# The inverse of the delta rule: its transpose by TensorE transposes instead of a second product per level

## The chip, the cores and the metric

The kernel runs on one core of one Trainium2 chip. The metric is the time of one execution on the device in microseconds, less is better.

## The reference

One inference step of a small decoder: two layers, 512 prompt tokens and 8 sample tokens, model width 1024. Each layer has a SwiGLU block, a mixer and another SwiGLU block. The mixer of the first layer is a retention, that of the second a gated delta rule with 8 heads of 128 by 128. Only the latter matters here:

```python
L = einsum('bnhid,bnhjd->bnhij', kc, kc) * exp(where(strict, diff, -inf)) * bc[..., :, None]
rhs = concatenate([vc * bc[..., None], kc * (bc * exp(b))[..., None]], axis=-1)
sol = triangular_solve(L + eye(c), rhs, left_side=True, lower=True, unit_diagonal=True)
P = einsum('bnhid,bnhjd->bnhij', qc, kc) * exp(where(causal, diff, -inf))
def step(S, xs):
    W = u_ - einsum('bhcd,bhde->bhce', wk_, S)
    o = einsum('bhcd,bhde->bhce', qd_, S) + einsum('bhij,bhje->bhie', p_, W)
    S = cd_[..., None, None] * S + einsum('bhcd,bhce->bhde', kd_, W)
```

with `diff[i, j] = b[i] - b[j]`, b the running sum of the log decays a in a chunk, and beta in bc. The sample tokens do the same with a chunk of one token: each has a state per head that is read, updated with the key times a weighed difference of value and read-out, and read with the query.

## The kernel before, in words

Everything is written for five engines by hand, each with its own list of instructions, and semaphores that count named steps. The lists of steps are `GDN_T` (TensorE), `GDN_V` (VectorE), `GDN_A` (ScalarE) and `GDN_P` (GpSimd). The order in a list is the order on the engine.

The delta rule runs for two groups g of four heads (GG = 4). For a group, TensorE first makes the projections (`unit`), the other engines the convolution and norms. Then come two pairs p of chunks of 128 tokens. The pair works in two sets of tiles, chain 0 in banks 4 to 7 and chain 1 in banks 0 to 3, so that one chunk's work covers the other's waits.

For each chunk c the kernel makes br, the running sums b[j] of every column spread to all rows. VectorE multiplies the triangle `ut` by the column of log decays (step aut, into t1), and TensorE multiplies by `ones`. From br comes `dd` on VectorE, from that the decays d1 (GpSimd and ScalarE) and d2, and from the product kk of the keys the matrix L (step L), its first level and `m` (m0). TensorE transposes m into `mt` through PSUM.

The inverse of I + L is built by doubling, in levels l = 1 to 6 (LV = 6), on blocks of 2**l rows. `m` holds the inverse so far and `mt` its transpose. A level has, for each chunk and each of four heads:

- t: the level's part of L (tile la or lb, masked by GpSimd, step l) with mt; ScalarE copies the odd blocks to t1 and, in a step z ahead of it, fills the even blocks with zeros.
- a: m with t1; VectorE subtracts the odd blocks from mt.
- b: t1 with m; VectorE subtracts the even blocks from m (not in the last level).

`four(bank, left, right, name)` is one product for four heads. In float32 each head's product is two instructions with a weight load each, so a four is eight instructions. A transpose of a head is one instruction.

The sample tokens are put between the levels by `sample_step`: r (level 1) reads the states with the keys, one column per product; VectorE makes the weights wa, wb, wc in `wt`; dg is a diagonal matrix of them per sample, which `wr` on TensorE multiplies by ones, so that each row holds the weights (levels 2 and 4); VectorE forms kw and adds it to the decayed state (se on GpSimd, sn on VectorE); os reads the new state with the query (levels 3 and 5), oz copies it out.

After the levels come u, wk, w, o, s: the solution, the outputs and the state S. Parts of the output projection (`first_half`) lie between them in the second pair.

Of the kernel before, what the change touches and what calls it, by code (L numbers as in the profile page):

```python
# [26 lines left out]
ALU = mybir.AluOpType  # L27
ACT = mybir.ActivationFunctionType


P = 128
# [65 lines left out]
def pairs(before, level, late, samples=None, early={}, norm={}):  # L97

    out = []
    for p in range(2):  # L100
        both = (2 * p, 2 * p + 1)
        extra = lambda at_: norm.get(at_, "").split() if p else []
        out += extra("start")
        for i, group in enumerate(before):
            for c in both:
                out += [f"{n}.{c}" for n in group.split()]
                out += extra(f"before{i}.{c}")
        for l in range(1, LV + 1):
            for group in level:
                if group == "a b" and l == LV:  # L110
                    out += extra("last level")
                for c in both:
                    out += [f"{n}{l}.{c}" for n in group.split() if not (l == LV and n in ("b", "z"))]
                    if group == "a b" and l in early and c % 2 == 0:
                        out += [f"os{GC * p + b}" for b in early[l]]
            if samples and l in samples:
                out += [f"{n}{p}" for n in samples[l][0].split()]
                out += [f"{n}{GC * p + b}" for b in samples[l][1] for n in samples[l][2].split()]
            out += extra(f"level{l}")
        for group in late:  # L120
            for c in both:
                for n in group.split():
                    out += [f"{n}.{c}"] + extra(f"{n}.{c}")
    return " ".join(out)


def each(n, *names):
# [25 lines left out]
                   + " ".join(f"bc{m}" for m in SPREAD_AFTER.get(n, [])) for n in range(16)),  # L153
    pairs(["br kt vt kk", "qk mt"], ["t", "a b"], ["u wk", "w o s"],
          early={3: (0,), 5: (2,)}, samples={1: ("r", (), ""), 2: ("", (0, 1), "wr"), 3: ("", (1,), "os"), 4: ("", (2, 3), "wr"), 5: ("", (3,), "os")},
# [3 lines left out]
    "uz s0", each(11, "ux", "ca", "cb", "cc", "cd"), "ri rh rl ux11 ca11 cb11 cc11 cd11", each(8, "dq"),  # L159
    pairs(["aut", "dd n2", "L l0 m0", "pt qd"], ["a b"], ["W S"],  # L160
          {1: ("wa wb wc", (0, 1), "dg"), 2: ("", (0, 1), "kw sn"), 3: ("", (0, 1, 2, 3), "oz"), 4: ("", (2, 3), "kw sn"),
           5: ("", (2, 3), "oz")},
          norm={"before1.2": "ssA", "level4": "rnA", "level5": "rhA rlA", "last level": "yA0 yA1", "level6": "yzA0 yzA1 loA0 loA1",
                "S.2": "xa0", "W.3": "xa1", "S.3": "xa2"}).replace("oz2 oz3", "dg2 dg3", 1).replace("oz6 oz7", "dg6 dg7", 1),
    "xa3 xa4 rnB rhB rlB xa5 xa6 yB0 yzB0 yB1 yzB1 xa7 loB0 yB2 yzB2 loB1 yB3 yzB3 loB2 loB3"]))
GDN_A = Steps(" ".join([
    "ctc", each(4, "si", "sq"), "si4 cse0 sq4 si5 sq5 si6 sq6 si7 sq7 si8 cse1 si9 rt si10 si11 cse2",
    pairs(["eb kb d1 kd vb", "d2", "mt"], ["z", "t"], ["u wk", "oc"],
          norm={"start": each(4, "sqA"), "before1.3": "sz rtA", "wk.2": "hiA0 hiA1"}),
# [57 lines left out]
def build(nc, a, outs):  # L227
    with ExitStack() as ctx:
# [468 lines left out]
        def _(pe):  # L697
# [238 lines left out]
            def gdn_body(ph, g):  # L936
# [77 lines left out]
                def first_half(n):  # L1014
# [9 lines left out]
                    did(m_, f"hu{n}")  # L1024

                v("dq7")
                act_("si11")
                def sample_step(p, l, step):
# [11 lines left out]
                    if l in (2, 4) and step == 2:  # L1040
                        for b in range(GC * p + l - 2, GC * p + l):
                            v(f"dg{b}")
                            did(nc.tensor.matmul(ps[:, 5 - 4 * (b % 2), :], ones[:], sq[:, b % 2, 0:GG * P], start=True, stop=True), f"wr{b}")  # L1043
                    if l in (3, 5) and step:
# [7 lines left out]
                for p in range(2):  # L1052
# [4 lines left out]
                    for c, bb, ch in both:  # L1057
                        at_ = slice(c * P, (c + 1) * P)
                        if p == 0 and c == 1:
                            unit(15)  # L1060
                            pe.wait_ge(acc_free, ph.unit0 + GDN_UNITS * g + 16)
                        v(f"aut.{c}")
                        did(nc.tensor.matmul(ps[:, bb, :], ones[:], ch["t1"][:].rearrange("p h n -> p (h n)"), start=True, stop=True), f"br.{c}")
                        for n, src, name in ((1, gk, "kt"), (2, gv, "vt")):
# [30 lines left out]
                    for l in range(1, LV + 1):  # L1095
                        for c, bb, ch in both:
                            pe.wait_ge(gdn_p, Q(f"l{l}.{c}", g))
                            if l == 1:
                                act_(f"mt.{c}")
                            else:  # L1100
                                v(f"a{l - 1}.{c}")
                                act_(f"t{l - 1}.{c}")
                            four(bb + 3, ch["lb" if l % 2 else "la"], ch["mt"], f"t{l}.{c}")
# [7 lines left out]
                        for c, bb, ch in both:  # L1111
                            act_(f"t{l}.{c}")
                            if l == 1:
                                v(f"dd.{c}")
                                act_(f"eb.{c}")
                            else:
                                v(f"b{l - 1}.{c}")
                            four(bb, ch["m"], ch["t1"], f"a{l}.{c}")
                            if l < LV:
                                four(bb + 2, ch["t1"], ch["m"], f"b{l}.{c}")  # L1120
                            sample_step(p, l, 1 + c % 2)
# [114 lines left out]
        def _(act):  # L1236
# [105 lines left out]
            def gdn_body(ph, g, last):  # L1342
# [50 lines left out]
                for p in range(2):  # L1393
# [41 lines left out]
                    for l in range(1, LV + 1):  # L1435
                        for c, bb, ch in both:
                            if l < LV:
                                t_(f"mt.{c}" if l == 1 else f"b{l - 1}.{c}")
                                none = levels[LV][:, P // 2:P // 2 + 2 ** l].rearrange("p (o j) -> p o j", o=1)
                                dst = blocks(flat(ch["t1"]), l, 0)  # L1440
                                nc.scalar.activation(dst, none.broadcast_to([P, dst.shape[1], 2 ** l]), ACT.Copy)\
                                    .then_inc(gdn_a, A.did(f"z{l}.{c}"))
                        for c, bb, ch in both:
                            t_(f"t{l}.{c}")
# [83 lines left out]
        def _(dve):  # L1528
# [252 lines left out]
            def gdn_body(ph, g, last):  # L1781
# [74 lines left out]
                def sample_step(p, l):  # L1856
# [13 lines left out]
                    if l in (2, 4):  # L1870
                        for b in range(first + l - 2, first + l):
                            t_(f"wr{b}")
                            did(tt(dg[b % 2], by_head(5 - 4 * (b % 2)), heads(gk[:, :, SEQ + b]), ALU.mult), f"kw{b}")
                            dve.wait_ge(gdn_p, Q(f"se{b}", g))
                            v(f"kw{b}")
                            did(tt(g_ring[:, b % RING], g_ring[:, b % RING], dg[b % 2], ALU.add), f"sn{b}")
                    if l in (3, 5):
                        for b in range(first + l - 3, first + l - 1):
                            t_(f"os{b}")
                            did(nc.vector.tensor_copy(gq[:, :, SEQ + b], ps[:, 5 - 4 * (b % 2), 0:GG]), f"oz{b}")  # L1880
                    if l in (1, 3):
                        if l == 3:
                            v(f"sn{first + 1}")
                        for b in range(first + l - 1, first + l + 1):
                            did(tt(dg[b % 2], every(ident[:]), heads(wt[:, :, b]), ALU.mult), f"dg{b}")

# [21 lines left out]
                for p in range(2):  # L1908
# [3 lines left out]
                    for c, bb, ch in both:  # L1912
                        if p:
                            t_(f"s.{c - 2}")
                            v(f"S.{c - 2}")
                        else:
                            dve.wait_ge(c_stored, 144 * (g + 1))
                            act_("cse2")
                        did(tt(ch["t1"][:], every(ut), heads(small[:, 5, c, h0:h0 + GG]), ALU.mult), f"aut.{c}")
                    for c, bb, ch in both:  # L1920
                        if p == 0 and c == 1:
                            gate_unit(3)
                        t_(f"br.{c}")
                        did(tt(ch["dd"][:], by_head(bb), hs(bcol, c), ALU.subtract), f"dd.{c}")
                        v(f"dd.{c}")
# [23 lines left out]
                    for l in range(1, LV + 1):  # L1949
# [5 lines left out]
                        for c, bb, ch in both:  # L1955
                            t_(f"a{l}.{c}")
                            act_(f"mt.{c}" if l == 1 else f"t{l}.{c}")
                            v(f"m0.{c}" if l == 1 else f"b{l - 1}.{c}")
                            mine = blocks(flat(ch["mt"]), l, 1)
                            did(tt(mine, mine, blocks(ps[:, bb, :], l, 1), ALU.subtract), f"a{l}.{c}")  # L1960
                            if l < LV:
                                t_(f"b{l}.{c}")
                                mine = blocks(flat(ch["m"]), l, 0)
                                did(tt(mine, mine, blocks(ps[:, bb + 2, :], l, 0), ALU.subtract), f"b{l}.{c}")
                        sample_step(p, l)
# [190 lines left out]
```

## Time and profile before

| | us |
|---|---|
| median of 3 runs (lowest, highest) | 2808.83 (2807.74, 2809.3) |
| the profiled execution, its time | 2808.29 |
| its span (first to last instruction) | 2806.6 |
| mean granted clock of TensorE over the span | 0.974 of 2.4 GHz |
| TensorE busy with products | 2652.6 (95%) |
| VectorE, ScalarE, GpSimd busy | 1304.8, 821.3, 305.5 |

The delta rule's stage lies from about 1790 to 2385 us of the span. Matmuls overlap and their ends are modelled, so for TensorE the distance between starts is what to read, or the loads of weights (PEld). A granted clock of 1.00 is 2.4 GHz and 0.50 is 1.2 GHz.

### The profile page before, as it was taken

How to read it: one execution, taken by the hardware profiler on the slowest of the kernel's cores; microseconds unless marked ns; L12 is line 12 of the kernel's file. 1: busy time of each engine (PE TensorE's matmuls, PEld its weight loads, DVE VectorE, ACT ScalarE, POOL GpSimd, SP SyncE). 2: the span in 40 equal slices, each digit the busy share in tenths (PEclk: the TensorE clock that was granted, in tenths of full speed). 3: DMA queues.
4: the chain of work that ended last, by engine and by line, in shares of the span. 5: the costliest groups of instructions: out<-in, count | busy, mean ns of one | idle time of the engine just before them, and what ended most of it. 6: DMA issues, size and time to landing. Idle time of an engine off the chain costs nothing.

```text
span 2806.6 us, 49074 instructions
## 1 busy us (share of the span) xinstructions
PE 2652.6 (95%) x20705; PEld 2538.2 (90%) x20705; DVE 1304.8 (46%) x1653; ACT 821.3 (29%) x1045; POOL 305.5 (11%) x307
## 2 busy tenths in 40 slices
PE   7999999999999999999999999898889889999997
PEld 6999998888888899999999999788788778999997
DVE  4444234646463644433344433565546645544323
ACT  3222222323232432222222222333423332322222
POOL 1000001202020200000100001003410343100000
PEclk9999999999999999999999999999999999999999
DMA  4332233515152433323433323220011200333231
GB/s 121 91 90 81 80 103 109 189 64 191 62 186 67 145 88 90 90 75 89 117 90 90 85 81 89 92 78 16 31 67 61 63 31 20 91 90 90 72 93 62
DMA packets 340962, 246.81 MB, mean 88 GB/s; under 512 B 9540, under 2 KB 322044, under 8 KB 340832
## 3 DMA queue, kind: packets, MB, share of 16 engines
q1 hardware_dynamic: 326480, 197.32, 23.9%
q0 software_dynamic: 14352, 47.58, 4.6%
q8 instruction: 103, 1.69, 0.2%
q14 instruction: 27, 0.22, 0.0%
HBM read 218.81 MB, written 26.05 MB: 87 GB/s over the span
## 4 chain that ended last, share of the span: by engine, by line
PE 83%; DVE 9%; ACT 4%; issue 4%; POOL 1%; DMA 0%; SPq 0%; DVEq 0%; POOLq 0%; ACTq 0%
PE ps L720 56%; PE ps L904 11%; PE ps L1092 6%; ACT wh L1242 1%; PE ps L802 1%; DVE cv L1832 1%; DVE wl L1532 1%; PE ps L757 1%; PE ps L1036 1%; PE ps L811 0%; PE ps L1043 0%; PE ps L823 0%; PE ps L1010 0%; PE ps L1048 0%; DVE xl L1538 0%
## 5 line engine op out<-in xcount | busy, mean ns | idle before, releaser
L1532 DVE TENSOR_TENSOR wl<-raw,wh 128x2048 fp32r<-128x2048 f32 (+1 forms) x204 | 427.5, 2095 | 344.0 <-ACT wh L1242 344.0
L720 PE MATMUL ps<-xh,wh 128*128 128x260 f32 x2816 | 569.6, 283 | 4.9 <-DVE gate L2059 4.4
L720 PE MATMUL ps<-xh,wl 128*128 128x260 f32 x2816 | 568.8, 284 | 0.0
L720 PE MATMUL ps<-xl,wh 128*128 128x260 f32 x2816 | 568.0, 283 | 0.0
L1242 ACT ACTIVATE wh<-raw 128x2048 fp32r<-128x2048 f32 (+1 forms) x204 | 354.5, 1738 | 348.4 <-PE ps L720 212.2
L720 PEld LDWEIGHTS ps<-xh,wh 128*128 128x128 f32 x2816 | 436.1, 189 | 6.5 <-issue 5.2
L720 PEld LDWEIGHTS ps<-xh,wl 128*128 128x128 f32 x2816 | 435.6, 189 | 0.0
L720 PEld LDWEIGHTS ps<-xl,wh 128*128 128x128 f32 x2816 | 434.4, 189 | 0.0
L720 PE MATMUL ps<-hh,wh 128*128 128x260 f32 x1408 | 287.7, 286 | 13.5 <-DVE hl L2064 13.5
L720 PE MATMUL ps<-hl,wh 128*128 128x260 f32 x1408 | 285.4, 284 | 0.0
L720 PE MATMUL ps<-hh,wl 128*128 128x260 f32 x1408 | 285.4, 284 | 0.0
L904 PE MATMUL ps<-xh,wh 128*128 128x260 f32 x1280 | 269.9, 293 | 3.9 <-DVE x L1697 3.0
L904 PE MATMUL ps<-xl,wh 128*128 128x260 f32 x1280 | 262.0, 287 | 0.0
L904 PE MATMUL ps<-xh,wl 128*128 128x260 f32 x1280 | 261.8, 287 | 0.0
L2059 DVE TENSOR_TENSOR up<-ps,rinv 128x520 f32<-128x520 f32 x88 | 61.6, 700 | 381.2 <-PE ps L720 381.2
L720 PEld LDWEIGHTS ps<-hh,wh 128*128 128x128 f32 x1408 | 219.8, 191 | 14.3 <-issue 14.3
L720 PEld LDWEIGHTS ps<-hl,wh 128*128 128x128 f32 x1408 | 220.3, 191 | 0.0
L720 PEld LDWEIGHTS ps<-hh,wl 128*128 128x128 f32 x1408 | 219.3, 190 | 0.0
L904 PEld LDWEIGHTS ps<-xh,wh 128*128 128x128 f32 x1280 | 203.1, 195 | 16.1 <-issue 11.2
L904 PEld LDWEIGHTS ps<-xl,wh 128*128 128x128 f32 x1280 | 203.1, 194 | 0.0
L904 PEld LDWEIGHTS ps<-xh,wl 128*128 128x128 f32 x1280 | 202.6, 194 | 0.0
L1500 ACT ACTIVATE hh<-up 128x520 f32 (+1 forms) x88 | 56.2, 639 | 467.6 <-DVE up L2062 467.6
(352 smaller groups left out, 3034.6 us busy)
## 6 DMA issues: line engine op xcount, KB each, us to landing
raw<-in_ffn_gu_dram SPq DMA_DIRECT2D x176, 512.0 KB, 4.9
raw<-in_ffn_down_dram SPq DMA_DIRECT2D x64, 384.0 KB, 3.5
raw<-in_ret_w_in_dram SPq DMA_DIRECT2D x48, 512.0 KB, 4.5
raw<-in_ffn_down_dram SPq DMA_DIRECT2D x64, 320.0 KB, 3.9
s_ring<-in_state_ret_dram POOLq DMA_DIRECT2D x32, 512.0 KB, 6.8
out_dram<-s_ring POOLq DMA_DIRECT2D x32, 512.0 KB, 3.1
raw<-in_gdn_w_in_dram SPq DMA_DIRECT2D x32, 512.0 KB, 4.6
raw<-in_ret_w_out_dram SPq DMA_DIRECT2D x16, 512.0 KB, 4.4
```

The source lines that it names most:

```text
L720: m_ = nc.tensor.matmul(ps[:, 2 * q + h, 0:HALF], w_, v[:, kt0 + t, h * HALF:(h + 1) * HALF], start=b_, stop=e_)
L757: m_ = nc.tensor.matmul(o, rk[:, t, jb * P:(jb + 1) * P], rq[:, t, jb * P:SEQ], start=t == 0, stop=t == 1)
L802: m_ = nc.tensor.matmul(ps[:, 4 + e, jb * P:SEQ], vtok[:, jb, e * P:(e + 1) * P], pt[:, off[jb]:off[jb] + SEQ - P * jb], start=jb == 0, st ...
L904: m_ = nc.tensor.matmul(ps[:, 2 * q + h, 0:HALF], w_, v[:, t, h * HALF:(h + 1) * HALF], start=t == 0 and n == 0, stop=t == KT - 1 and n == 2)
L1036: m_ = nc.tensor.matmul(ps[:, 1, h * GC + b % GC:h * GC + b % GC + 1], g_ring[:, b % RING, h, :], gk[:, h, SEQ + b:SEQ + b + 1], start=Tru ...
L1092: m_ = nc.tensor.matmul(ps[:, bank, h * P:(h + 1) * P], left[:, h, :], right[:, h, :], start=True, stop=True)
L1242: nc.scalar.activation(wh[:, s, 0:cols], raw[:, s, 0:cols], ACT.Copy).then_inc(w_high, 1)
L1500: nc.scalar.activation(hh[:, j, :], up[:], ACT.Copy).then_inc(h_high, 1)
L1532: nc.vector.tensor_tensor(wl[:, s, 0:cols], raw[:, s, 0:cols], wh[:, s, 0:cols].bitcast(F32), ALU.subtract).then_inc(w_low, 1)
L1832: did(nc.vector.scalar_tensor_tensor(c_, r_[:, j:j + C_LEN], w_(j), c_, ALU.mult, ALU.add), f"{name}{n}")
L2059: nc.vector.tensor_tensor(halves(t_[:]), pair(g), halves(rinv[:]), ALU.mult).then_inc(acc_free, 1)
```

## The change

The second product per level, b, goes. In its place, at the start of the next level, TensorE transposes mt (just brought up to date by a), and ScalarE copies the even blocks of the level before to m. The zeros (z) are no longer needed, and a streams only the odd blocks of t1 and writes only these, 64 of 128 columns.

br and wr are made by `rows_of`: for each head the weights are one column repeated 128 times and the streamed matrix is `ut` or the identity. The steps aut and dg go; the wait for the stored convolution rows moves from aut to the first dd.

```diff
@@ GDN_T @@
-    pairs(["br kt vt kk", "qk mt"], ["t", "a b"], ["u wk", "w o s"],
+    pairs(["br kt vt kk", "qk mt"], ["b t", "a"], ["u wk", "w o s"],
@@ GDN_V @@
-    pairs(["aut", "dd n2", "L l0 m0", "pt qd"], ["a b"], ["W S"],
-          {1: ("wa wb wc", (0, 1), "dg"), 2: ("", (0, 1), "kw sn"), 3: ("", (0, 1, 2, 3), "oz"), 4: ("", (2, 3), "kw sn"),
+    pairs(["dd n2", "L l0 m0", "pt qd"], ["a"], ["W S"],
+          {1: ("wa wb wc", (), ""), 2: ("", (0, 1), "kw sn"), 3: ("", (0, 1), "oz"), 4: ("", (2, 3), "kw sn"),
@@ GDN_A @@
-    pairs(["eb kb d1 kd vb", "d2", "mt"], ["z", "t"], ["u wk", "oc"],
+    pairs(["eb kb d1 kd vb", "d2", "mt"], ["b t"], ["u wk", "oc"],
@@ TensorE @@
+                def rows_of(bank, column, right, name):
+                    for h in range(GG):
+                        m_ = nc.tensor.matmul(ps[:, bank, h * P:(h + 1) * P], column(h).broadcast_to([P, P]), right, start=True, stop=True)
+                    did(m_, name)
...
-                            v(f"dg{b}")
-                            did(nc.tensor.matmul(ps[:, 5 - 4 * (b % 2), :], ones[:], sq[:, b % 2, 0:GG * P], start=True, stop=True), f"wr{b}")
+                            v(f"wc{p}" if l == 2 else f"oz{b - 2}")
+                            rows_of(5 - 4 * (b % 2), lambda h: wt[:, h, b:b + 1], ident[:], f"wr{b}")
...
-                        v(f"aut.{c}")
-                        did(nc.tensor.matmul(ps[:, bb, :], ones[:], ch["t1"][:].rearrange("p h n -> p (h n)"), start=True, stop=True), f"br.{c}")
+                        rows_of(bb, lambda h: small[:, 5, c, h0 + h:h0 + h + 1], ut, f"br.{c}")
...
                                 v(f"a{l - 1}.{c}")
+                                for h in range(GG):
+                                    m_ = nc.tensor.transpose(ps[:, bb + 2, h * P:(h + 1) * P], ch["mt"][:, h, :], ident[:])
+                                did(m_, f"b{l - 1}.{c}")
                                 act_(f"t{l - 1}.{c}")
                             four(bb + 3, ch["lb" if l % 2 else "la"], ch["mt"], f"t{l}.{c}")
...
-                                v(f"b{l - 1}.{c}")
-                            four(bb, ch["m"], ch["t1"], f"a{l}.{c}")
-                            if l < LV:
-                                four(bb + 2, ch["t1"], ch["m"], f"b{l}.{c}")
+                                act_(f"b{l - 1}.{c}")
+                            for h in range(GG):
+                                m_ = nc.tensor.matmul(blocks(ps[:, bb, h * P:(h + 1) * P], l, 1), ch["m"][:, h, :], blocks(ch["t1"][:, h, :], l, 1),
+                                                      start=True, stop=True)
+                            did(m_, f"a{l}.{c}")
@@ ScalarE @@
-                            if l < LV:
-                                t_(f"mt.{c}" if l == 1 else f"b{l - 1}.{c}")
-                                none = levels[LV][:, P // 2:P // 2 + 2 ** l].rearrange("p (o j) -> p o j", o=1)
-                                dst = blocks(flat(ch["t1"]), l, 0)
-                                nc.scalar.activation(dst, none.broadcast_to([P, dst.shape[1], 2 ** l]), ACT.Copy)\
-                                    .then_inc(gdn_a, A.did(f"z{l}.{c}"))
-                        for c, bb, ch in both:
+                            if l > 1:
+                                t_(f"b{l - 1}.{c}")
+                                nc.scalar.activation(blocks(flat(ch["m"]), l - 1, 0), blocks(ps[:, bb + 2, :], l - 1, 0), ACT.Copy)\
+                                    .then_inc(gdn_a, A.did(f"b{l - 1}.{c}"))
@@ VectorE @@
+                            if l == 4:
+                                v(f"sn{b - 2}")
                             did(tt(dg[b % 2], by_head(5 - 4 * (b % 2)), heads(gk[:, :, SEQ + b]), ALU.mult), f"kw{b}")
...
-                    if l in (1, 3):
-                        if l == 3:
-                            v(f"sn{first + 1}")
-                        for b in range(first + l - 1, first + l + 1):
-                            did(tt(dg[b % 2], every(ident[:]), heads(wt[:, :, b]), ALU.mult), f"dg{b}")
...
-                            dve.wait_ge(c_stored, 144 * (g + 1))
-                            act_("cse2")
-                        did(tt(ch["t1"][:], every(ut), heads(small[:, 5, c, h0:h0 + GG]), ALU.mult), f"aut.{c}")
...
+                        if c == 0:
+                            dve.wait_ge(c_stored, 144 * (g + 1))
+                            act_("cse2")
                         did(tt(ch["dd"][:], by_head(bb), hs(bcol, c), ALU.subtract), f"dd.{c}")
...
-                            v(f"m0.{c}" if l == 1 else f"b{l - 1}.{c}")
+                            v(f"m0.{c}" if l == 1 else f"a{l - 1}.{c}")
                             mine = blocks(flat(ch["mt"]), l, 1)
                             did(tt(mine, mine, blocks(ps[:, bb, :], l, 1), ALU.subtract), f"a{l}.{c}")
-                            if l < LV:
-                                t_(f"b{l}.{c}")
-                                mine = blocks(flat(ch["m"]), l, 0)
-                                did(tt(mine, mine, blocks(ps[:, bb + 2, :], l, 0), ALU.subtract), f"b{l}.{c}")
```

## Rows read from the trace of the kernel before

**Rows 1.** The page: busy time, share and count of each engine.
```profile
PE 2652.6 (95%) x20705; PEld 2538.2 (90%) x20705; DVE 1304.8 (46%) x1653; ACT 821.3 (29%) x1045; POOL 305.5 (11%) x307
```
**Rows 2.** Windows over the four inverses (levels 1 to 6, u and wk).
```profile
core 0: us, PE busy (x) PEld busy (x) DVE busy (x) ACT busy (x) POOL busy (x), PEclk, DMA share, GB/s
1920.50:1966.80 46.30, 46.30 (x378) 44.39 (x377) 26.32 (x45) 10.99 (x26) 18.96 (x15) 0.96 0.08 24
...
1996.70:2046.70 50.00, 49.98 (x381) 47.83 (x382) 26.54 (x49) 11.17 (x28) 16.91 (x13) 0.91 0.01 1
...
2228.70:2273.20 44.50, 44.50 (x377) 42.54 (x376) 26.42 (x46) 10.73 (x26) 19.24 (x15) 1.00 0.09 25
...
2303.20:2350.20 47.00, 46.92 (x380) 44.79 (x381) 26.45 (x49) 11.15 (x28) 16.92 (x13) 0.97 0.01 2
```
**Rows 3.** Timeline of TensorE, level 3 of the first pair: start, length, instructions.
```profile
1936.69 1.88 PE L1043 MATMUL ps<-sq,ones 128*128 128x512 f32 x4
1938.41 1.95 PE L1092 MATMUL ps<-mt,lb 128*128 128x128 f32 x16
1940.19 1.06 PE L1092 MATMUL ps<-t,m 128*128 128x128 f32 x8
1941.08 1.06 PE L1092 MATMUL ps<-m,t 128*128 128x128 f32 x8
1941.98 0.95 PE L1048 MATMUL ps<-gq,g_ring 128*128 128x1 f32 x8
```
**Rows 4.** Loads by line (ns min/median/max), then timeline rows of loads and of VectorE.
```profile
L1036 PEld LDWEIGHTS ps<-gk,g_ring x128: 192/192/333, 1924.0 to 2313.6; 128*128 128x128 f32 x128
...
L976 PEld LDWEIGHTS ps<-rst,gpick x32: 182/185/330, 1875.6 to 2205.8; 40*128 40x128 f32 x32
...
1911.57 0.47 PEld L1066 LDWEIGHTS ps<-ident,gv 128*128 128x128 f32 x4
1912.01 0.97 PEld L1071 LDWEIGHTS ps<-gk 128*128 128x128 f32 x8
...
1933.65 3.38 DVE L1885 TENSOR_TENSOR sq<-ident,ssq 128x512 f32<-128x512 f32 x2
```
**Rows 5.** Timeline around the first br of two pairs.
```profile
1897.42 1.29 DVE L1919 TENSOR_TENSOR t<-gcon,small 128x512 f32<-128x512 f32 x2
1898.23 0.50 PEld L1063 LDWEIGHTS ps<-t,ones 128*128 128x128 f32 x2 [1.78 <-DVE t L1919]
...
1977.50 0.69 DVE L1989 TENSOR_TENSOR gs<-gs,ps 128x512 f32<-128x512 f32 x1 [3.06 <-PE ps L1092]
...
1978.90 0.30 PEld L1063 LDWEIGHTS ps<-t,ones 128*128 128x128 f32 x2 [1.64 <-DVE t L1919]
```
**Rows 6.** Timeline of the last level of the first pair, three engines.
```profile
1959.66 1.87 PEld L1092 LDWEIGHTS ps<-mt,la 128*128 128x128 f32 x16
...
1960.87 0.39 ACT L1445 ACTIVATE t<-ps 128x256 f32<-128x256 f32 x1 [5.87 <-PE ps L1092]
1961.45 1.87 PEld L1092 LDWEIGHTS ps<-t,m 128*128 128x128 f32 x16
...
1962.65 0.42 DVE L1960 TENSOR_TENSOR mt<-mt,ps 128x256 f32<-128x256 f32 x1 [2.62 <-PE ps L1092]
```
**Rows 7.** Windows cut at the changes of the granted clock.
```profile
1917.30:1924.10 6.80, 5.32 (x26) 5.06 (x26) 6.73 (x8) 4.39 (x7) 5.14 (x3) 0.50 0.00 0
...
1995.90:2006.10 10.20, 9.38 (x44) 9.41 (x45) 1.30 (x3) 3.00 (x8) 0.00 (x0) 0.50 0.00 1
...
2303.00:2306.40 3.40, 3.12 (x15) 3.15 (x15) 0.00 (x0) 1.64 (x5) 0.00 (x0) 0.51 0.02 5
...
1992.40:1995.80 3.40, 0.63 (x4) 0.42 (x4) 3.40 (x5) 3.37 (x3) 3.40 (x3) 1.00 0.00 0
```
**Rows 8.** Timeline and windows at the lower clock, in three places.
```profile
1996.72 3.75 PE L1092 MATMUL ps<-mt,lb 128*128 128x128 f32 x16 [2.95 <-ACT mt L1402]
2000.27 1.71 PE L1036 MATMUL ps<-gk,g_ring 128*128 128x1 f32 x8
...
2303.28 3.55 PE L1092 MATMUL ps<-mt,lb 128*128 128x128 f32 x16 [2.95 <-ACT mt L1402]
...
534.82 1.78 PE L862 MATMUL ps<-osq_s,ones 128*128 128x8 f32 x8 [2.44 <-DVE osq_s L1669]
...
534.90:538.30 3.40, 3.40 (x16) 3.40 (x17) 0.94 (x5) 1.55 (x2) 0.00 (x0) 0.51 0.32 110
...
2795.27 1.09 PE L1231 MATMUL ps<-ident,yy 128*128 128x128 f32 x4
...
2794.50:2798.00 3.50, 3.50 (x18) 2.61 (x17) 3.15 (x5) 2.44 (x7) 0.00 (x0) 0.50 0.00 0
2798.00:2801.40 3.40, 2.67 (x19) 1.60 (x17) 0.00 (x0) 3.06 (x9) 0.00 (x0) 1.00 0.64 246
```

More of the change, by code:

```diff
@@ L109, in pairs @@
             for group in level:
-                if group == "a b" and l == LV:
+                if group == "a" and l == LV:
                     out += extra("last level")
                 for c in both:
-                    out += [f"{n}{l}.{c}" for n in group.split() if not (l == LV and n in ("b", "z"))]
-                    if group == "a b" and l in early and c % 2 == 0:
+                    out += [f"{n}{l - (n == 'b')}.{c}" for n in group.split() if not (l == 1 and n == "b")]
+                    if group == "a" and l in early and c % 2 == 0:
                         out += [f"os{GC * p + b}" for b in early[l]]
@@ L159 @@
     "uz s0", each(11, "ux", "ca", "cb", "cc", "cd"), "ri rh rl ux11 ca11 cb11 cc11 cd11", each(8, "dq"),
-    pairs(["aut", "dd n2", "L l0 m0", "pt qd"], ["a b"], ["W S"],
-          {1: ("wa wb wc", (0, 1), "dg"), 2: ("", (0, 1), "kw sn"), 3: ("", (0, 1, 2, 3), "oz"), 4: ("", (2, 3), "kw sn"),
+    pairs(["dd n2", "L l0 m0", "pt qd"], ["a"], ["W S"],
+          {1: ("wa wb wc", (), ""), 2: ("", (0, 1), "kw sn"), 3: ("", (0, 1), "oz"), 4: ("", (2, 3), "kw sn"),
            5: ("", (2, 3), "oz")},
-          norm={"before1.2": "ssA", "level4": "rnA", "level5": "rhA rlA", "last level": "yA0 yA1", "level6": "yzA0 yzA1 loA0 loA1",
-                "S.2": "xa0", "W.3": "xa1", "S.3": "xa2"}).replace("oz2 oz3", "dg2 dg3", 1).replace("oz6 oz7", "dg6 dg7", 1),
+          norm={"before0.2": "ssA", "level4": "rnA", "level5": "rhA rlA", "last level": "yA0 yA1", "level6": "yzA0 yzA1 loA0 loA1",
+                "S.2": "xa0", "W.3": "xa1", "S.3": "xa2"}),
     "xa3 xa4 rnB rhB rlB xa5 xa6 yB0 yzB0 yB1 yzB1 xa7 loB0 yB2 yzB2 loB1 yB3 yzB3 loB2 loB3"]))
@@ L1912, in gdn_body @@
                     for c, bb, ch in both:
[L1913 to L1916, printed above, removed]
-                            dve.wait_ge(c_stored, 144 * (g + 1))
-                            act_("cse2")
-                        did(tt(ch["t1"][:], every(ut), heads(small[:, 5, c, h0:h0 + GG]), ALU.mult), f"aut.{c}")
-                    for c, bb, ch in both:
                         if p == 0 and c == 1:
```

## The prediction, made before the changed kernel was run

> **What bounds the kernel now.** I read the page first. TensorE is busy for 95% of the span [rows 1], and the part of the kernel that the diff touches is small: four stretches, one for each pair of chunks of each head group. The windows cut over them show TensorE busy for all but a few hundredths of a microsecond, VectorE for about half, ScalarE for a fourth and GpSimd for under a half [rows 2]. The four last 46.3, 50.0, 44.5 and 47.0 us, 187.8 together: TensorE's queue alone sets the end of a stretch, and what VectorE or ScalarE is spared there is worth nothing. The same rows hold a second thing. The four do the same work to within four short products, yet differ by 5.5 us, and the granted clock differs with them: 0.96, 0.91, 1.00, 0.97.
>
> Then the timeline. One product of four heads ("a four": 8 instructions) goes out every 0.89 us: a three starts at 1940.19, its b at 1941.08, the sample product at 1941.98 [rows 3]. That last one streams a single column per instruction and still takes 0.9 us until the next load; its loads take 192 ns [rows 4]. So a four costs 0.89 us because of its eight loads of 128 columns, not because of what it streams. A set of four transposes is four instructions: 0.44 us from the first load to the next group's [rows 4].
>
> **The change, part by part, with the clock at 2.4 GHz.**
>
> *b products.* Levels 1 to 5 lose the four b of both chunks: 10 x 0.89 = 8.9 us per stretch. Levels 2 to 6 gain the transposes of both chunks: 10 x 0.44 = 4.4 us. Net -4.5, and -17.9 for four stretches.
>
> *The a products with odd blocks only* stream 64 columns instead of 128. By the one-column row they still cost 0.89 us. Bounds: half of that (12 x 4 fours x 0.45 = -21 us) if the columns set the pace after all; twice that (+43 us) if the blockwise reads and writes stall the engine. I take 0, since there is twice the time that the columns need.
>
> *Repeated columns.* A 512-column product of the samples costs half of 1.72 us (the four instructions from 1936.69 to 1938.41) [rows 3]; it becomes a four of 0.89. With 16 of these and 8 for br: 24 x 0.03 = +0.8 us. Loads from one repeated column are in the trace already and take 185 ns against 192 [rows 4]; if they took twice the time, 24 x 0.89 = +21 us. I take +0.8.
>
> *br without VectorE's product.* This lies outside the stretches, on the path. In the first pair the last dq ends just before 1897.42 and TensorE gets br only at 1898.23; in the second, the state update ends at 1978.19 and br starts at 1978.90 [rows 5]. With a hand-over of 0.1 us that leaves 0.7 and 0.6 us, twice each: -2.6 us. What is late next is the same chain behind it (dd, GpSimd's d1, ScalarE's spreads, m), all of which moves up. The wait for the stored convolution rows moves to dd; VectorE went on to aut at 1897.42 without idling, so the rows were out by then, and a later wait costs nothing.
>
> *New waits.* TensorE now waits before the transposes for VectorE's a, and before a for ScalarE's copy of b. Hand-overs from the last level [rows 6]: first load of a four to ScalarE's start 1.21 us, the copy 0.39; first load to VectorE's start 1.20, its subtraction 0.42; then about 0.1. From a level's start T, the queue goes: transposes, t, transposes, t until T+2.7, a of the first chunk, then at T+3.57 a of the second. Its t began at T+1.79, so ScalarE is done at 1.79 + 1.21 + 0.39 = 3.39, ready at 3.5. The next level begins at T+4.47, the first chunk's a is ready at 2.68 + 1.20 + 0.42 + 0.1 = 4.40. Both fit by less than 0.1 us, and behind these waits stand the whole rest of the level and the samples. I take 0; with hand-overs 0.2 us longer, 0.4 us in each of levels 2, 4 and 6 (in the others sample work stands between): +5 us. GpSimd, whose masks each t needs, is busy for under half of each stretch [rows 2] and stays ahead.
>
> *VectorE and ScalarE.* Forty subtractions of b, forty zero fills, sixteen diagonal matrices (3.38 us for two in the first case [rows 4]) and eight br products go away; forty copies of b come. None of it is on the path: 0, and if a gain lay there it would already show as TensorE idling.
>
> Sum at a full clock: -17.9 + 0.8 - 2.6 = -19.7 us.
>
> **The clock.** That sum assumes 2.4 GHz, and here the change bites. Low stretches at 1.2 GHz touch three of the four inverses: until 1924.1, from 1995.9 to 2006.1, and until 2306.4 [rows 7]. Within the inverses that is 3.6 + 9.4 + 0 + 3.2 = 16.2 us, and each costs half its length, since 16 instructions take 3.55 us there instead of 1.8: 8.1 us now. The falls came behind stretches in which the engine did little (0.63 us of work in 3.40 before 1995.9).
>
> Why did one low stretch last 10.2 us and another 3.4? From 1996.72 the engine had work without a gap: t for 3.5 us, then the one-column products for 1.7, and the clock stayed at 1.2 GHz until 2006.1. In the fourth pair the same t were enough [rows 8]. At 534.9 to 538.3 the engine again issued without a gap, half of it products of eight columns, and the clock stayed low [rows 8]. Reading: loads and narrow products do not count as work for the clock; streamed columns do.
>
> Under this reading the change thins the stream. Level 1 behind its t is now sample products (3.6 us) and two a of 64 columns: 5.4 us that stream as much as 0.9 us of full products. Before, four full fours stood among them. The second half of levels 3 and 5 becomes a, sample, a, sample: 3.6 us with 0.9 us of streaming. These are as thin as the idle stretches that the falls followed. Estimate per pair: one low stretch of 6.8 us from level 1 on (as the one to 1924.1), one of 3.4 us behind each of levels 3 and 5 (as the one to 2306.4), and 4 us around the start as now: 17.7, say 18. Four pairs: 72 - 16.2 = 56 us more at half speed, +28 us. Bounds: 3.4 us more per pair (+7) and, with 10.2 and twice 6.8 us, +48.
>
> *A rule against the change.* The transposes stream too. From 2794.5 to 2798.0 the engine did nothing but transposes, at 1.2 GHz, and then had 2.4 GHz [rows 8]. The Trainium skill, "TensorE: Matmul & The Clock Gate" (Part 4: PE-mode transpose), says that transposes do not count as busy for the clock. By that the new transposes, 4.4 us of each inverse, would thin the stream further: with one more low stretch of 3.4 us per pair, 4 x 1.7 = +7 us, an estimate of 2823. The measurement speaks against it, so I count them as work and give no extra time.
>
> **The sum.** -19.7 + 28 = +8.3 us on the profiled execution's own 2808.3 us: 2816.6. That execution stands 0.5 us below the median of the runs shown, so the forecast for a median is 2817.
>
> **Rivals.**
>
> *The clock does not care.* If narrow products hold a clock that is up, or 64 columns count like 128, the full-clock sum stands: 2808.3 - 19.7, about 2788. For it: in this trace no fall came while the engine issued without a gap. Against it: the two rises that did not come. Chance 0.20.
>
> *The clock falls in level 1 only*, for the lower bound of +7: 2808.3 - 12.7, about 2796; up to 2802 with 6.8 us. Levels 3 and 5 are less thin and shorter. Chance 0.13.
>
> *Blockwise access stalls TensorE.* At level 1 the a products read and write runs of two columns. The point from which it decides is the pace of an instruction: above 0.11 us. A quarter more on 48 fours is +11 us, on top of the clock's cost: 2828, the slowest case. For it: no product of before reads or writes in blocks. Against it: half the engine's time is spare there. The Trainium skill, "SBUF — State Buffer" (SBUF: two separate sides), says of PSUM that any non-contiguous pattern slows matmuls significantly; no row of before shows one. Chance 0.06.
>
> The clock case as summed has 0.61, with a range of its own from 2806 to 2826.
>
> **How the numbers follow.** 0.2% is 5.6 us, about what a measurement of this kernel can tell from no change. Slower (above 2814.4): 0.63 of the clock case, 0.38, and the stall, 0.06: 0.44. Faster (below 2803.2): the two milder cases, nearly all, 0.33, less what lies near the line: 0.31. Same: the rest, 0.25. The range from 2787 to 2826 drops about half of the first rival, most of the stall and the clock case's upper tail: not quite 2 in 10.
>
> **What the profile after should show.** The four inverses again with TensorE busy throughout, a at 0.89 us per four and transposes at 0.44; fewer instructions, but a granted clock clearly below 0.9 over them, near 0.8, with falls from level 1 on and behind levels 3 and 5 while the engine never idles. br directly behind dq and the state update. If the clock stays above 0.95 there, the first rival has it and the inverses last about 170 us together instead of 199 or so. TensorE idling with ScalarE's b or t as releaser would show that the hand-overs were too tight; a four of a above 0.95 us at 2.4 GHz would show the stall.

## The result and the profile after

| | before | after |
|---|---|---|
| median of 20 runs each (lowest, highest), us | 2807.87 (2800.39, 2812.62) | 2814.73 (2809.97, 2820.53) |
| ratio | | 1.0025, 95% interval 1.0017 to 1.0032 |
| span of the profiled execution, us | 2806.6 | 2812.8 |
| mean granted clock over the span | 0.974 | 0.963 |

The change makes the kernel 6.9 us slower, although it gives TensorE less to do. The windows over the four inverses of the changed kernel, in the columns of [rows 2]:

```profile
1923.20:1970.00 46.80, 46.80 (x362) 46.80 (x361) 17.96 (x31) 10.87 (x26) 17.96 (x15) 0.85 0.07 24
1999.20:2046.40 47.20, 47.08 (x363) 46.85 (x364) 18.47 (x35) 11.02 (x27) 15.86 (x13) 0.86 0.01 1
2228.00:2277.60 49.60, 49.60 (x362) 49.60 (x361) 17.86 (x31) 10.86 (x26) 17.58 (x15) 0.80 0.08 22
2308.50:2356.30 47.80, 47.75 (x363) 47.53 (x364) 19.16 (x35) 10.93 (x27) 15.39 (x13) 0.85 0.00 1
```

TensorE is busy all through, and VectorE has a third less work (17.96 us against 26.32). But the inverses last 191 us together against 188, at a granted clock of 0.80 to 0.86 against 0.91 to 1.00. What happens inside the first one, in windows cut at the changes of the clock:

```profile
1927.20:1930.60 3.40, 3.40 (x32) 3.40 (x32) 1.26 (x2) 0.36 (x1) 0.00 (x0) 1.00 0.31 89
1930.60:1937.40 6.80, 6.80 (x35) 6.80 (x35) 2.54 (x4) 0.79 (x2) 3.22 (x3) 0.50 0.32 112
1937.40:1944.20 6.80, 6.80 (x63) 6.80 (x63) 3.62 (x6) 1.92 (x5) 6.80 (x7) 1.00 0.00 1
1944.20:1947.60 3.40, 3.40 (x34) 3.40 (x32) 0.66 (x2) 0.41 (x2) 2.32 (x2) 1.00 0.00 0
1947.70:1951.10 3.40, 3.40 (x18) 3.40 (x18) 0.32 (x3) 0.38 (x1) 0.00 (x0) 0.50 0.02 5
```

The clock falls at 1930.6 and at 1947.7, both times behind 3.4 us in which TensorE was busy for the whole time, with 32 to 34 instructions and no gap. The timeline says with which:

```profile
1926.91 1.10 PE L1042 MATMUL ps<-gk,g_ring 128*128 128x1 f32 x8
1927.88 1.09 PE L1127 MATMUL ps<-t,m 128*128 128x64 f32 x8
1928.80 1.00 PE L1042 MATMUL ps<-gk,g_ring 128*128 128x1 f32 x8
1929.66 1.08 PE L1127 MATMUL ps<-t,m 128*128 128x64 f32 x8
1930.59 3.45 PE L1042 MATMUL ps<-gk,g_ring 128*128 128x1 f32 x16
1933.90 1.09 PE L1108 MATMUL ps<-ident,mt 128*128 128x128 f32 x4
1934.78 1.91 PE L1097 MATMUL ps<-mt,la 128*128 128x128 f32 x8
1936.49 1.06 PE L1108 MATMUL ps<-ident,mt 128*128 128x128 f32 x4
...
1942.31 1.06 PE L1097 MATMUL ps<-mt,lb 128*128 128x128 f32 x8
1943.20 0.60 PE L1108 MATMUL ps<-ident,mt 128*128 128x128 f32 x4
1943.64 1.06 PE L1097 MATMUL ps<-mt,lb 128*128 128x128 f32 x8
1944.53 1.00 PE L1127 MATMUL ps<-t,m 128*128 128x64 f32 x8
1945.37 1.00 PE L1054 MATMUL ps<-gq,g_ring 128*128 128x1 f32 x8
1946.24 1.08 PE L1127 MATMUL ps<-t,m 128*128 128x64 f32 x8
1947.16 1.30 PE L1054 MATMUL ps<-gq,g_ring 128*128 128x1 f32 x8
```

Level 1 from 1926.91 and the second half of level 3 from 1944.53: the odd-block a of 64 columns and one-column sample products, nothing else. A group starts every 0.8 to 0.9 us while the clock is up (1944.53, 1945.37, 1946.24), as a full four did. From 1930.59 to 1933.90 it is 16 instructions in 3.3 us instead of 1.8. The clock falls where the prediction put it and for the reason that it gave. The transposes are priced right too: t starts at 1942.31, the transposes at 1943.20, the next t at 1943.64, 0.44 us later.

The start of br, timeline of loads and VectorE, answering to [rows 5]:

```profile
1897.98 2.58 DVE L1861 TENSOR_TENSOR gk<-gk,ps 128x520 f32<-128x520 f32 x4
...
1900.61 1.57 PEld L1029 LDWEIGHTS ps<-gcon,small 128*128 128x128 f32 x7 [1.00 <-DVE gk L1861]
...
1980.71 0.69 DVE L1983 TENSOR_TENSOR gs<-gs,ps 128x512 f32<-128x512 f32 x1 [3.06 <-PE ps L1097]
1981.45 0.97 PEld L1029 LDWEIGHTS ps<-gcon,small 128*128 128x128 f32 x8 [0.97 <-DVE gs L1983]
```

br now follows 0.05 us behind the end of the last dq (1897.98 + 2.58 = 1900.56) and of the state update (1980.71 + 0.69 = 1981.40), where 0.7 to 0.85 us lay between before.

### The profile page after: what moved, and what is told of

It reads as the page before. It is cut to its first block, busy times and chain, and to the rows that moved or that the text cites. A ratio compares the mean times of both kernels' runs of the same rounds, so it can differ in the third digit from the quotient of the medians.

```text
span 2812.8 us, 48984 instructions
## 1 busy us (share of the span) xinstructions
PE 2662.6 (95%) x20689; PEld 2558.9 (91%) x20689; DVE 1268.2 (45%) x1589; ACT 820.8 (29%) x1045; POOL 300.1 (11%) x307
## 4 chain that ended last, share of the span: by engine, by line
PE 84%; DVE 8%; ACT 4%; issue 3%; DMA 0%; POOL 0%; SPq 0%; DVEq 0%; POOLq 0%; ACTq 0%
PE ps L720 56%; PE ps L904 12%; PE ps L1097 3%; PE ps L1127 2%; PE ps L802 2%; ACT wh L1251 1%; DVE cv L1838 1%; DVE wl L1538 1%; PE ps L1029 1%; PE ps L1108 1%; PE ps L811 1%; PE ps L1042 1%; PE ps L757 1%; DVE s_ring L1629 0%; PE ps L1054 0%
```

## Experiments

All ratios are against the kernel before, in executions taken beside it. They are not the quotients of the medians shown (for E4 that would be 0.9941 and not 0.9925), and by the intervals a difference of two experiments is only known to some 5 us. The changed kernel stands at 1.0025. There is one profile for each kernel: it shows the mechanism, and the medians show the size.

**E1: full a.** The changed kernel with a as a product of 128 columns.

```diff
-                            for h in range(GG):
-                                m_ = nc.tensor.matmul(blocks(ps[:, bb, h * P:(h + 1) * P], l, 1), ch["m"][:, h, :], blocks(ch["t1"][:, h, :], l, 1),
-                                                      start=True, stop=True)
-                            did(m_, f"a{l}.{c}")
+                            four(bb, ch["m"], ch["t1"], f"a{l}.{c}")
...
```

The part left out has ScalarE zero t1 once per pair.

> The changed kernel with one thing undone: the a products stream all 128 columns of t1 again and write the whole bank (t1 is zeroed once per pair by ScalarE); the subtraction still reads only the odd blocks. TensorE thus streams more, in the same number of instructions. Theory 1 (the clock falls because the stream is thin): the low stretches inside the four inverses go from tens of us to about 12, the inverses last about 168 us together instead of 191, and the kernel takes about 0.9925 of the kernel before. Rival 2 (a and its copies hand over too slowly) and rival 3 (the inverse by transposes costs more elsewhere): no gain, 1.0025 or worse as ScalarE has 1.2 us more per pair.

Measured: 2794.7 us, ratio 0.9949 (0.9936 to 0.9963). Twice the columns in as many instructions, and the kernel is 20 us faster than the changed one. The third and fourth inverse in its profile:

```profile
2216.00:2256.10 40.10, 40.10 (x362) 40.05 (x361) 18.82 (x32) 11.81 (x28) 18.21 (x15) 1.00 0.10 27
2285.40:2335.30 49.90, 49.89 (x364) 49.65 (x365) 19.29 (x35) 11.99 (x29) 15.43 (x13) 0.81 0.00 1
```

The third is what was hoped for, 40.1 us against 44.5 before. The fourth starts at the lower clock and stays there for 19 us. The inverses last 175 us together, not 168, and the ratio falls short of the expected 0.9925; 7 us are 0.0025 of the kernel.

**E2: the kernel before with half a.** Only the same few lines put into the kernel before, the other way round; b stays.

> The kernel before with only the a products cut to the odd blocks (64 columns); b stays a product of full width and nothing else changes. No TensorE time can be saved, since a four of 64 columns is paced by its loads. Theory 1: the stream of levels 1, 3 and 5 gets thinner, though b still stands in it: some 30 us of low clock in the four inverses instead of 13 to 16, ratio about 1.003 (1.001 to 1.005). Rival 3 (blockwise reads and writes stall the engine): also slower, but with a four of a above 0.9 us at 2.4 GHz. If narrow products don't matter: 1.000.

Measured: 2815.11 us, ratio 1.0021 (1.0009 to 1.0032). Three inverses are as in [rows 2], one is not:

```profile
1920.60:1966.90 46.30, 46.30 (x379) 44.39 (x378) 26.14 (x45) 10.99 (x26) 18.77 (x15) 0.96 0.08 24
1996.80:2053.20 56.40, 56.40 (x381) 54.23 (x382) 27.37 (x49) 11.03 (x28) 16.51 (x13) 0.80 0.01 1
2235.70:2280.30 44.60, 44.60 (x378) 42.64 (x377) 26.28 (x45) 10.87 (x26) 19.11 (x15) 1.00 0.09 25
2310.20:2357.10 46.90, 46.90 (x380) 44.73 (x381) 26.49 (x49) 11.01 (x28) 16.91 (x13) 0.97 0.01 1
```

The second began at the lower clock, as before, but now took 23 us to leave it instead of 9. That makes 30 us of low clock in the four, as expected, though the whole of the increase lies in this one start and no new fall came. The third, at 1.00 throughout, is 44.6 us as before: 64 columns in blocks cost no more than 128, and no less. So it is no stall of the blockwise access, and there was nothing to gain from the columns either.

**E3: the changed kernel with wide samples.** a stays at 64 columns.

```diff
-                                m_ = nc.tensor.matmul(ps[:, 1, h * GC + b % GC:h * GC + b % GC + 1], g_ring[:, b % RING, h, :],
-                                                      gk[:, h, SEQ + b:SEQ + b + 1], start=True, stop=True)
+                                n = 32 * (h * GC + b % GC)
+                                m_ = nc.tensor.matmul(ps[:, 1, n:n + 32], g_ring[:, b % RING, h, :],
+                                                      gk[:, h, SEQ + b:SEQ + b + 1].broadcast_to([P, 32]), start=True, stop=True)
...
-                                m_ = nc.tensor.matmul(ps[:, 5 - 4 * (b % 2), h:h + 1], g_ring[:, b % RING, h, :],
-                                                      gq[:, h, SEQ + b:SEQ + b + 1], start=True, stop=True)
+                                m_ = nc.tensor.matmul(ps[:, 5 - 4 * (b % 2), h * P:(h + 1) * P], g_ring[:, b % RING, h, :],
+                                                      gq[:, h, SEQ + b:SEQ + b + 1].broadcast_to([P, P]), start=True, stop=True)
...
```

> The changed kernel, a left at 64 columns in blocks, but the one-column products of the samples stream a repeated column: 32 columns for the reads of level 1 and 128 for those of levels 3 and 5, in as many instructions. Results are the same; nothing is saved, and nothing of the inverse itself changes. Theory 1: the clock stays up for most of it, about 24 us low instead of 70, and the ratio falls from 1.0025 to about 0.995. Rival 3 (blockwise a products stall) and rival 2 (hand-overs): nothing changes, 1.0025.

Measured: 2798.66 us, ratio 0.9958 (0.9942 to 0.9973). This is the run that decides. Nothing of the inverse is touched, nothing is saved, only useless columns are streamed beside it, and 16 us come back. A stall of a, slow hand-overs or slow repeated columns could not have gone away by this. Its first two inverses:

```profile
1917.90:1961.30 43.40, 43.40 (x361) 43.35 (x361) 19.38 (x32) 10.69 (x26) 17.89 (x15) 0.92 0.08 25
1990.60:2040.40 49.80, 49.55 (x362) 49.33 (x363) 18.97 (x35) 10.95 (x28) 15.41 (x13) 0.81 0.00 1
```

The other two are like these. The falls behind levels 3 and 5, where the samples now stream 128 columns, are gone; behind level 1, where they stream 32, one of 6.8 us is left in the first and third inverse; and the second and fourth start low for 19 us. With 51 us this profile holds far more low clock than the 24 expected, and its execution was the second slowest of six. That the 16 us are the clock's is seen over all executions: the span times one less the mean granted clock is 102 us on average in the changed kernel and 85 in this one, and what is left of the span is 2710 and 2712 us.

**E4: full a and wide samples together.**

> Both together: full a products and widened sample products. Theory 1: the inverses keep 2.4 GHz but for their starts, about 9 us low, near 165 us together, ratio about 0.992, a little under the version with full a alone. If the first rival of the clock were right (narrow products don't matter), all four of these kernels would lie within 0.1% of the changed kernel.

Measured: 2791.07 us, ratio 0.9925 (0.9908 to 0.9942). The ratio is as expected; the profile, of the slowest of six executions, shows more low clock than expected, 38 us instead of 9, and 180 us of inverses instead of 165. The first pair of each group keeps 2.4 GHz (40.2 and 40.1 us), the second starts low and stays low for 19 us (49.8 and 49.9). Against E1 the medians differ by 3.6 us and the intervals overlap, so what wide samples add to a full a is not shown.

**E5: repeated columns alone.** br and wr from repeated columns in the kernel before, b and a as they were (the br, wr, aut and dg parts of the change's own diff).

> The kernel before with only the second part of the change: br and wr from repeated columns, no aut and no dg on VectorE; the inverse stays as it was, with b products. Priced in the prediction at -2.6 us (br starts without VectorE's product) and +0.8 us (24 fours in place of single products): -1.8 us, ratio 0.9994, from 0.998 to 1.000. If loads of one repeated column were slow, +10 to +20 us: 1.004 to 1.007, with the gaps between the instructions of br and wr above 0.11 us.

Measured: 2807.67 us, ratio 0.9993 (0.9983 to 1.0002). The size is as priced, and within the noise of no change.

**E6: the kernel before with wide samples.** The control to E3, with the same edit.

> Control: the kernel before with only the widened sample products (32 and 128 repeated columns instead of one). Theory 1: the clock stayed up in those stretches anyway, since b and a stood among the sample products, so nothing is to be had but perhaps an earlier rise in a pair that starts low: ratio 1.000 (0.998 to 1.001). If widening were a gain in itself, about 0.993, as the changed kernel gained from it.

Measured: 2809.71 us, ratio 1.0001 (0.9992 to 1.0010). Wide samples are worth nothing where full a and b stand between them.

**E7: products with the identity.** E4 with the transposes as products.

```diff
-                                    m_ = nc.tensor.transpose(ps[:, bb + 2, h * P:(h + 1) * P], ch["mt"][:, h, :], ident[:])
+                                    m_ = nc.tensor.matmul(ps[:, bb + 2, h * P:(h + 1) * P], ch["mt"][:, h, :], ident[:], start=True, stop=True)
```

> The version with full a and widened samples, but the transposes of mt written as products with the identity (8 instructions instead of 4, same result). Theory: the whole gain of the new inverse is that a transpose of a head is one load of 128 columns and a product two; so 40 groups cost 0.89 instead of 0.44 us: +18 us against the same version with transposes, ratio about 0.999 instead of 0.9925. If transposes did not count as work for the clock, the products would win some of that back, and the difference would be clearly under 18 us.

Measured: 2807.4 us, ratio 0.9996 (0.9987 to 1.0006), 16.3 us above E4. By the ratios it is 0.0071, 20 us. Both fit the 18 expected. So the gain of the new inverse at full clock is that the transposes of a chunk are four instructions where a four of products is eight.

**E8: filled starts.** E4 with products that nobody reads where TensorE would wait ahead of the inverses.

```diff
                         did(m_, f"qk.{c}")
+                        v(f"dd.{c}")
+                        act_(f"eb.{c}")
+                        for h in range(2 * GG):
+                            nc.tensor.matmul(ps[:, bb, h % GG * P:(h % GG + 1) * P], gk[:, h % GG, at_], gk[:, h % GG, at_], start=True, stop=True)
                         act_(f"vb.{c}")
...
+                    for h in range(3 * GG if p else GG):
+                        nc.tensor.matmul(ps[:, 4, h % GG * P:(h % GG + 1) * P], gk[:, h % GG, at_], gk[:, h % GG, at_], start=True, stop=True)
                     for l in range(1, LV + 1):
```

> The version with full a and widened samples, and besides useless full-width products in the gaps in which TensorE waits for the first inverse steps (two fours per chunk behind qk, and one or three fours ahead of level 1, into a bank that is free there; nobody reads them). In the profile of the version without them, the second pair of each group starts its inverse at 1.2 GHz and stays there for 19 us (each such start costs 9 us). Theory 1: with the engine streaming up to the first level the clock is up at the start: -10 to -18 us, ratio 0.987 to 0.989, the inverses 161 to 165 us together. If what decides is something else than the stream before, no change or a loss of up to 6 us where the fillers do not fit in the gaps.

Measured: 2783.63 us, ratio 0.9912 (0.9899 to 0.9926), the fastest version, though not the 0.987 to 0.989 expected. Its inverses:

```profile
1924.10:1964.10 40.00, 40.00 (x362) 40.00 (x361) 18.08 (x31) 11.31 (x28) 17.44 (x14) 1.00 0.09 28
1993.40:2034.30 40.90, 40.70 (x362) 40.48 (x363) 18.70 (x35) 11.87 (x30) 15.86 (x13) 1.00 0.01 2
2215.50:2255.60 40.10, 40.10 (x362) 40.10 (x362) 18.11 (x31) 11.40 (x28) 17.46 (x14) 1.00 0.10 27
2285.20:2326.10 40.90, 40.74 (x362) 40.52 (x363) 18.73 (x35) 11.87 (x30) 15.87 (x13) 1.00 0.00 1
```

All four at 2.4 GHz, 161.9 us. That is the mechanism as expected. The gain over E4 was 7 us, less than the 10 to 18 that I took from E4's one profile: that execution had a span of 2797.0 us where the runs went from 2780 to 2799, so it showed more low clock than most.

**E9: full a in level 1 only.** E1's edit with `if l == 1`, samples narrow.

> The changed kernel with full a products in level 1 only (t1 zeroed once per pair); levels 2 to 6 keep 64 columns, samples stay at one column. In the profile of the changed kernel the low stretches that begin in or just behind level 1 with TensorE never idle last 6.8, 6.8, 10.2 and 6.8 us, 31 of the 62 us of the inverses; each costs half its length. Theory (level 1 is the thinnest): some 10 to 15 us back, ratio about 0.998 (0.997 to 0.999). If the falls behind levels 3 and 5 carried most of the cost: 1.000 to 1.002.

Measured: 2807.33 us, ratio 0.9995 (0.9982 to 1.0008). The median gives back 7 us instead of 10 to 15, and the ratio lies above the range expected. Its profile has inverses of 43.4, 53.2, 43.0 and 53.1 us: the first of each group holds 6.8 and 6.3 us of low clock, the two second ones start low and hold 26 us each. No fall behind level 1 is left in it, and seven came behind levels 3 and 5. What each place costs in the median stays open, as the starts cover it.

**E10: the changed kernel with filled starts alone.**

> The changed kernel with only the useless products ahead of the inverses; a stays at 64 columns and the samples at one. Theory 1: the starts are at 2.4 GHz (14 us of low clock less, -7 us), but the clock falls in level 1 all the same, since what follows is as thin as before: ratio about 1.000 (0.998 to 1.002), far from the 0.991 of the version with full a, widened samples and the same fillers. If the falls came from the idle starts and not from the thin levels: 0.991 here too.

Measured: 2805.05 us, ratio 0.9992 (0.9979 to 1.0004). Its four inverses start at 2.4 GHz and last 43.2, 45.7, 44.9 and 47.3 us, with 41 us of low clock. So the thin levels bring the clock down by themselves, also from a full start.

**E11: the kernel before with filled starts.**

> The kernel before with the same useless products ahead of the inverses and nothing else. Its inverses hold 16 us of low clock, all at their starts. Theory 1: these go, -8 us, ratio about 0.997 (0.996 to 0.999). It says how much of the gain of the best version (0.991) is the fillers' and how much the new inverse's.

Measured: 2800.93 us, ratio 0.9977 (0.9969 to 0.9986), 6 us less than before where 8 were expected. No low clock is left in its inverses: 179.8 us together. Against E8's 161.9 that is the new inverse at the same clock, -17.9 us, and the medians (2783.63 against 2800.93) say -17.3.

**All together.** The low clock in the four inverses by place, from the profiles, in us. A low stretch costs a little less than half its length: a four of t takes 1.71 us in it (1934.78 to 1936.49 in the changed kernel) and 0.89 otherwise, so 0.48 of the stretch. The last column is the inverses less that.

| | at the start | behind level 1 | behind levels 3 and 5 | inverses | at full clock |
|---|---|---|---|---|---|
| before | 16 | 0 | 0 | 187.7 | 179.9 |
| E2, half a | 30 | 0 | 0 | 194.3 | 179.9 |
| E11, filled starts | 0 | 0 | 0 | 179.8 | 179.8 |
| E5, repeated columns | 11 | 0 | 0 | 185.9 | 180.5 |
| E6, wide samples | 16 | 0 | 0 | 187.5 | 179.9 |
| E7, identity products | 11 | 0 | 0 | 185.7 | 180.4 |
| changed | 14 | 31 | 17 | 191.2 | 161.5 |
| E10, filled starts | 0 | 24 | 17 | 181.2 | 161.6 |
| E9, full a in level 1 | 41 | 0 | 24 | 192.7 | 161.7 |
| E3, wide samples | 38 | 14 | 0 | 186.6 | 162.0 |
| E1, full a | 27 | 0 | 0 | 174.7 | 161.6 |
| E4, both | 38 | 0 | 0 | 180.2 | 162.1 |
| E8, both and filled starts | 0 | 0 | 0 | 161.9 | 161.9 |

With the low clock taken off, every version with eight instructions per chunk and level in the place of b lasts 179.8 to 180.5 us and every one with transposes 161.5 to 162.1. So the work and the clock account for all of them, and little is left for a stall or a wait.

## Why the prediction was right, and where its sizes were off

*b products and transposes.* Predicted -17.9 us, and +0.5 of the samples' 0.8 within the inverses: -17.4. E8 against E11 measures -17.9, and the table gives -18.4 for the changed kernel itself.

*a with 64 columns.* Predicted 0 with bounds of -21 and +43 us. E2's inverse at 1.00 throughout lasts 44.6 us, before 44.5: 0.

*Repeated columns and br.* Predicted -1.8 us together; E5's ratio of 0.9993 is about -2 us, not told from zero. The loads of one repeated column take 190 ns in the changed kernel (median of 64), so they are not slow. In the trace br moved up by 0.8 and 0.65 us, so nearer -2.9 than -2.6.

*New waits.* Predicted 0, with hand-overs that fit by less than 0.1 us. In the profile after TensorE waits for nobody in the first inverse, and is idle for no more than 0.12 us in any (47.20 less 47.08).

*The clock.* The step that carried the sign held: the clock falls behind thin stretches with the engine never idle. Nothing in the trace of before had shown that; all 29 falls there follow 3.4 us in which TensorE was busy for 2.42 us at most, while nine falls in the inverses of the changed kernel follow 3.4 us without a gap. The size was somewhat too high. I had 72 us of low clock in the inverses, 56 more than before, at +28 us; the profile has 62, 46 more, and each costs 0.48 of its length and not half: +22. Working back from the medians it is 6.9 + 17.3 = 24 us with what E8 and E11 measure at full clock, or 27 with the predicted 19.7. Over all executions the span times one less the mean granted clock is 102 us on average in the changed kernel and 73 before; these 30 us more count low clock during waits too, so they are an upper bound. The places were not quite as laid out either: the falls in level 1 came in all four pairs, for 6.8, 6.8, 10.2 and 6.8 us, but only five more stretches followed in the later levels, 3.4 us each, where I had put two in each pair.

*The sum.* Predicted -19.7 + 28 = +8.3, measured +6.9. By the medians of E8 and E11 the full-clock part is -17.3; if that holds for the changed kernel, the clock's part is +24, and the two errors, 2 and 4 us, have opposite signs. The mechanism is shown, but neither part is known to better than a few us, and that the sum came within 1.4 us is in part luck.

*The execution that is profiled* has 3.2 us of its difference before the delta rule's inverse is even reached (the last dq ends at 1897.38 before and 1900.56 after). Runs of either kernel spread over 10 us, and low stretches at the starts are probably a good part of that: with the starts filled E8's five executions lie within 4 us, where E4's six spread over 19. One profile gives the mechanism; the size comes from the medians.

*The rivals.* That the clock does not care is refuted by E1, E3 and the trace. A fall in level 1 only is refuted by the trace (the fall at 1947.7), and E9 and E10 show falls behind levels 3 and 5 too. The stall is refuted by E2 (44.6 us against 44.5) and E3.

*The rule against the change.* I had weighed what the Trainium skill says in "TensorE: Matmul & The Clock Gate" (Part 4: PE-mode transpose), that transposes do not count as busy for the clock. The rows of before spoke against it: 3.5 us of nothing but transposes at 1.2 GHz, then 2.4 GHz [rows 8]. E8 adds that two groups of transposes in each of levels 2 to 6, among full products, run at a granted clock of 1.00. E7, with products in their place, doesn't decide: it is 16.3 us slower by the medians and 20 by the ratios, and the extra loads alone cost 18 (40 groups by 0.89 less 0.44), so a few us that the clock might have won back would not be seen. No fall came in E8's inverses at all, and fewer in the changed kernel's than I had summed without that rule, so its further 7 us show nowhere. Whether a transpose counts as much as a product stays open.

## What to carry to other kernels

An engine that is busy without a gap can still lose its clock. In this kernel a float32 product of 128 columns or fewer takes the time of its weight loads (0.89 us per four for 1, 64 and 128 columns), so a narrower product saved nothing, and where only narrow ones stood together the clock fell. Before cutting columns of a product that is paced by its loads, look at what stands around it; where only narrow products remain, keep them wide, or repeat a column, which cost no time here (E6). And compare an edit on a clock-bound stretch at equal clock (here with filled starts in both), for the price of the work and that of the clock are two terms that can cancel.

## What the runs showed of the hardware that was not expected

Columns and products that change no result made the kernel faster: wide samples by 16 us (E3), a full product in place of a half by 20 us (E1), and fillers by 6 us in the kernel before (E11) and by 7 us on top of E4 (E8).

How long a start at the lower clock holds differs widely. In the second pair of a group it was 9.4 and 3.2 us in the kernel before, 23 and 3 with half a (E2), 4.5 and 19 with full a (E1), 19 and 19 in E3, E4 and E9, and only 3.0 and 4.4 in the changed kernel itself, whose levels are the thinnest, though there the clock fell again soon after. What decides between a short and a long start is not shown. In E1's fourth inverse TensorE issued without a gap for all of the 19 us.
